# Output projection of the mixing block as seven products of quarters

## What was changed

The merged activations (tokens by inner dimension) and `w_out` (inner dimension by columns) are each cut into four 512x512 quarters. Seven products of quarters, each with four token tiles, four inner tiles and three matmuls of 512 columns, replace the eight that a plain product has. Four sums of weight quarters are made by GpSimd much earlier, after the HGRN window's sums, and put into a DRAM buffer of their own; the sums of activation quarters and all result sums are made by VectorE. `x` is loaded by quarters, one of them into a buffer of its own (`x22`), and added. The query's weights are loaded after two of the late weight splits. The rest of the diff is buffers, shifted counts of semaphores and the helpers `quarter_hi`/`quarter_lo` and `out_weight_hi`/`out_weight_lo`, which are the two halves of a split.

```diff
-            for b0, name in ((B_OUT, "w_out"), (B_Q, "w_q_x"), (B_O, "w_o_x")):
+            w_o = wk("w_out")
+            t2, t1, t4, t3 = [osum_d[i].rearrange("k p n -> p k n") for i in range(4)]
+            for j, src in enumerate((w_o[:, 0:4, 0:HALF], w_o[:, 4:8, 0:HALF], t2, t3)):
+                b = Blk(B_OUT + j)
+                sp.wait_ge(w_lo, b.count(-2))
+                if j == 2:
+                    sp.wait_ge(sum_io, 64)
+                sp.dma_start(wide(raw, b), src).then_inc(w_ld[b.slot], 16)
+            sp.wait_ge(br_done, 16)
+            sp.dma_start(ev[:], t4).then_inc(out_ld[2], 16)
+            for j, src in enumerate((t1, w_o[:, 4:8, HALF:D])):
+                b = Blk(B_OUT + 2 + j)
+                sp.wait_ge(w_lo, b.count())
+                sp.dma_start(wide(raw, b), src).then_inc(out_ld[j], 16)
+            sp.wait_ge(part_lo, PART0 + 2)
+            for b0, name in ((B_Q, "w_q_x"), (B_O, "w_o_x")):
...
+            def out_weights(i):
+
+                for k in range(2):
+                    rows_ = A["w_out"][0][(4 * k + i) * P:(4 * k + i + 1) * P, :]
+                    pool.dma_start(ow[:, i % 2, 2 * k:2 * k + 2], rows_.rearrange("p (h n) -> p h n", h=2)).then_inc(a_ld[i % 2], 16)
+
+            def out_weight_sums(i):
+
+                pool.wait_ge(a_ld[i % 2], 32 * (i // 2 + 1))
+                x11, x12, x21, x22_ = [ow[:, i % 2, n] for n in range(4)]
+                line(pool.tensor_tensor(x22_, x22_, x12, ALU.subtract))
+                line(pool.tensor_tensor(x12, x12, x11, ALU.subtract))
+                line(pool.tensor_tensor(x11, x11, x22_, ALU.add))
+                line(pool.tensor_tensor(x21, x21, x11, ALU.subtract))
+                pool.dma_start(osum_d[:, i].rearrange("q p n -> p q n"), ow[:, i % 2]).then_inc(sum_io, 16)
+                pool.wait_ge(sum_io, 16 * (i + 1))
+
+            pool.wait_ge(s_ev, PRODUCTS * N_HS)
+            out_weights(0)
+            for i in range(4):
+                if i < 3:
+                    out_weights(i + 1)
+                out_weight_sums(i)
...
-            for j in range(4):
-                pool.dma_start(acc[:, :, j * BC:(j + 1) * BC], x[:, j * BC:(j + 1) * BC].rearrange("(t p) n -> p t n", p=P)) \
-                    .then_inc(x_ld[j], 16)
+            def x_quarter(j, dst, r, h):
+
+                pool.dma_start(dst, x[at(r * HALF, HALF), at(h * HALF, HALF)].rearrange("(t p) n -> p t n", p=P)).then_inc(x_ld[j], 16)
+
+            for r, h in ((0, 0), (0, 1), (1, 0)):
+                x_quarter(2 * r + h, acc[:, 4 * r:4 * r + 4, at(h * HALF, HALF)], r, h)
+            x_quarter(3, x22[:], 1, 1)
             pool.wait_ge(br_done, 16)
             pool.dma_start(na["gb"][:], A["norm_x_g"].to_broadcast([P, D])).then_inc(g2_ld, 16)
+            pool.wait_ge(*out_done(4, 3))
             pool.dma_start(kx[:], kxT_d.rearrange("(k p) m -> p k m", p=P)).then_inc(keys_ld, 16)
+            pool.wait_ge(s_ev, OUT_TAKEN + 9)
...
+            act.wait_ge(s_sum, 5)
+            quarter_hi(3, quarter(a_sum, 0, 1), o3_hi[:])
+            for t in range(4):
+                act.wait_ge(*out_done(0, t))
+                signal(act, act.activation(acc[:, 4 + t, HALF:D], ps[:, t], ACT.Copy), ev_done, Blk(B_OUT).unit(t))
+            act.wait_ge(s_sum, 6)
+            quarter_hi(4, o2[:], quarter(a_hi, 0, 0))
+            split_hi(Blk(B_OUT + 2))
+            act.wait_ge(s_sum, 7)
+            quarter_hi(5, quarter(a_raw, 0, 1), o1_hi[:])
+            quarter_hi(6, quarter(a_raw, 1, 1), quarter(a_hi, 1, 1))
+            split_hi(Blk(B_OUT + 3))
+            act.wait_ge(s_sum, 8)
+            quarter_hi(7, quarter(a_sum, 0, 1), quarter(a_hi, 1, 0))
+            act.wait_ge(*out_done(2, 3))
+            act.wait_ge(out_ld[0], 32)
+            out_weight_hi(0, wide(whi, Blk(B_OUT)), wide(raw, Blk(B_OUT)))
+            act.wait_ge(*out_done(3, 3))
+            act.wait_ge(out_ld[1], 32)
+            out_weight_hi(1, wide(whi, Blk(B_OUT + 1)), wide(raw, Blk(B_OUT + 1)))
+            act.wait_ge(*out_done(4, 3))
+            act.wait_ge(out_ld[2], 32)
+            act.wait_ge(op_lo, 3 * KT)
+            out_weight_hi(2, quarter(a_hi, 0, 1), ev[:])
+            split_hi(Blk(B_Q))
...
-                    for k in range(KT - 2):
-                        operand_lo(2 * KT + k, a_hi, a_lo, a_raw)
+                    for k in range(4):
+                        dve.wait_ge(a_ld[k], 80 if k < 2 else 16)
+                    out_sum(5, quarter(a_sum, 0, 1), quarter(a_raw, 0, 0), quarter(a_raw, 0, 1), ALU.subtract)
+                    quarter_lo(0, quarter(a_raw, 0, 0), quarter(a_hi, 0, 0), quarter(a_lo, 0, 0))
...
-            natural_add(B_OUT, 0)
...
+            def out_add(i, *tiles):
+
+                r, h = {0: (0, 0), 1: (0, 0), 2: (1, 1), 3: (1, 1), 4: (1, 1), 5: (0, 1), 6: (1, 0)}[i]
+                for t in tiles:
+                    dve.wait_ge(*out_done(i, t))
+                    if i == 0:
+                        dve.wait_ge(ev_done, Blk(B_OUT).unit(t))
+                    a = acc[:, 4 * r + t, at(h * HALF, HALF)]
+                    signal(dve, dve.tensor_tensor(a, a, ps[:, out_bank(i) + t], ALU.add), *out_taken(i, t))
+                    if i in (2, 5, 6):
+                        dve.sem_inc(ev_done, 1)
+
+            s1_, s3_ = quarter(a_raw, 0, 1), quarter(a_sum, 0, 1)
+            a22, acc12 = quarter(a_raw, 1, 1), acc[:, 0:4, HALF:D]
+            slot0, slot1 = Blk(B_OUT), Blk(B_OUT + 1)
+            out_sum(6, o2[:], a22, s3_, ALU.subtract)
+            out_sum(7, s1_, s1_, a22, ALU.add)
+            dve.wait_ge(x_ld[0], 16)
+            quarter_lo(3, s3_, o3_hi[:], o3_lo[:])
+            out_add(0, 0, 1, 2, 3)
+            quarter_lo(4, o2[:], quarter(a_hi, 0, 0), quarter(a_lo, 0, 0))
+            split_lo(Blk(B_OUT + 2))
+            line(dve.tensor_tensor(s3_, quarter(a_hi, 1, 0), o2[:], ALU.subtract))
+            out_sum(8, s3_, s3_, quarter(a_lo, 1, 0), ALU.add)
+            out_add(1, 0, 1, 2, 3)
+            split_lo(Blk(B_OUT + 3))
+            out_add(2, 0, 1, 2, 3)
+            dve.wait_ge(x_ld[1], 16)
+            line(dve.tensor_tensor(acc12, acc12, acc[:, 4:8, HALF:D], ALU.add))
+            quarter_lo(5, s1_, o1_hi[:], quarter(a_lo, 0, 1))
+            out_weight_lo(0, wide(raw, slot0), wide(whi, slot0), wide(wlo, slot0))
+            out_add(3, 0, 1, 2, 3)
+            quarter_lo(6, a22, quarter(a_hi, 1, 1), quarter(a_lo, 1, 1))
+            quarter_lo(7, s3_, quarter(a_hi, 1, 0), quarter(a_lo, 1, 0))
+            out_weight_lo(1, wide(raw, slot1), wide(whi, slot1), wide(wlo, slot1))
+            c22 = acc[:, 4:8, HALF:D]
+            dve.wait_ge(x_ld[2], 16)
+            line(dve.tensor_tensor(acc[:, 4:8, 0:HALF], acc[:, 4:8, 0:HALF], c22, ALU.add))
+            dve.wait_ge(x_ld[3], 16)
+            line(dve.tensor_tensor(c22, c22, x22[:], ALU.add))
+            for t in range(4):
+                dve.wait_ge(*out_done(4, t))
+                line(dve.tensor_tensor(acc12[:, t], acc12[:, t], ps[:, t], ALU.add))
+            out_add(4, 0, 1, 2, 3)
+            out_weight_lo(2, ev[:], quarter(a_hi, 0, 1), quarter(a_lo, 0, 1))
+            split_lo(Blk(B_Q))
+            out_add(5, 0, 1, 2)
+            norm_mul(10, na)
+            out_add(5, 3)
+            norm_mul(11, na)
+            norm_mul(12, na)
+            for t in range(NT):
+                if t < 4:
+                    out_add(6, t)
+                norm_lo(10 + t, t, a_hi, a_lo)
+                if t in (0, 1, 4, 5, 6):
+                    norm_mul(13 + t - t // 4 * 2, na)
...
-            natural(B_OUT, 2 * KT, 10, (range(KT - 2), range(KT - 2, KT)))
+            def out_pe(i, left, right):
+
+                for t in range(4):
+                    if i == 0:
+                        wait_bank(Blk(B_OUT), t)
+                    elif i >= 2:
+                        pe.wait_ge(*out_taken(i - 2, t))
+                    for k in range(4):
+                        for q, (sw, mw) in enumerate(((0, 0), (0, 1), (1, 0))):
+                            ins = pe.matmul(ps[:, out_bank(i) + t], left[sw][:, k, t * P:(t + 1) * P], right[mw][:, k],
+                                            start=k == 0 and q == 0, stop=k == 3 and q == 2)
+                    if t == 3 and i in OUT_SLOT:
+                        ins.then_inc(unit_done, 4)
+                    else:
+                        ins.then_inc(prod_done, 1)
+                    if i == PRODUCTS - 1:
+                        norm_tr(10 + t, na)
+
+            a11, a21, a12, a22 = [[quarter(t, k, h) for t in opA] for k in range(2) for h in range(2)]
+            slot0, slot1 = [[wide(t, Blk(B_OUT + n)) for t in W] for n in range(2)]
+            pe.wait_ge(w_lo, Blk(B_OUT).count())
+            pe.wait_ge(op_lo, 2 * KT + 1)
+            out_pe(0, a11, slot0)
+            pe.wait_ge(w_lo, Blk(B_OUT + 1).count())
+            pe.wait_ge(op_lo, 2 * KT + 3)
+            out_pe(1, a12, slot1)
```

(121 more changed lines are left out.)

## The computation

```python
        z = rmsnorm(x, norm_mix_g[l])
        proj = z @ w_in[l]
...
        merged = jax.nn.sigmoid(gate_m) * (y_m @ w_branch_m[l]) + jax.nn.sigmoid(gate_h) * (y_h @ w_branch_h[l])
        x = x + merged @ w_out[l]

        u = rmsnorm(x, norm_x_g[l])
...
        q_x = (u @ w_q_x[l]).reshape(bsz, seq, X_HEADS, X_HEAD_DIM)
...
        x = x + att @ w_o_x[l]
...
    return rmsnorm(x, norm_final_g)
```

## The kernel as it stood

| what | value |
|---|---|
| median of 3 runs | 2568.21 us |
| the profiled execution | 2570.34 us, span 2568.6 us |
| TensorE matmul busy | 2537.1 us (99%) |
| VectorE busy | 1641.1 us (64%) |
| ScalarE busy | 914.6 us (36%) |
| GpSimd busy | 751.1 us (29%) |
| granted TensorE clock, mean | 0.998 |
| output projection, first matmul | 1562.42 us |
| query projection, first matmul | 1659.83 us |

### Profiler output for the unedited kernel

How to read it: one execution, slowest core, us unless ns; L and a number is a source line. 1 busy time by engine, 2 the same in 40 slices (tenths; PEclk the granted TensorE clock), 3 DMA queues, 4 the chain that set the end, 5 groups by cost and what they waited for, 6 DMA issues and landing times. The chain is left out here.

```text
span 2568.6 us, 35010 instructions
## 1 busy us (share of the span) xinstructions
PE 2537.1 (99%) x13888; PEld 2198.3 (86%) x13888; DVE 1641.1 (64%) x1839; ACT 914.6 (36%) x1123; POOL 751.1 (29%) x705
## 2 busy tenths in 40 slices
PE   7999999999999999999999999999999999999998
PEld 7888888889999999998888889977898888888887
DVE  5675555338887888866655424433447998887557
ACT  6342222133343333332324422333233443343433
POOL 2033223002111121235552001167412465553001
PEclk9999999999999999999999999999999999999999
DMA  8323333432323323344444536155414233335755
GB/s 284 117 79 125 106 100 130 136 120 92 103 98 108 103 98 115 107 141 159 159 141 160 168 123 213 34 180 194 159 34 147 74 123 116 106 107 181 280 195 180
DMA packets 184194, 346.49 MB, mean 135 GB/s; under 512 B 10235, under 2 KB 113991, under 8 KB 184032
## 3 DMA queue, kind: packets, MB, share of 16 engines
q1 hardware_dynamic: 122560, 152.34, 18.2%
q0 software_dynamic: 32896, 118.44, 13.4%
q10 hardware_dynamic: 28576, 73.47, 7.8%
HBM read 239.00 MB, written 105.22 MB: 134 GB/s over the span
## 5 line engine op out<-in xcount | busy, mean ns | idle before, releaser
L2273 PE MATMUL ps<-whi,a_hi 128*128 128x256 f32 x1024 | 295.2, 288 | 1.2 <-DVE a_lo L2027 1.1
L2273 PE MATMUL ps<-whi,a_lo 128*128 128x256 f32 x1024 | 289.7, 283 | 0.0
L2273 PE MATMUL ps<-wlo,a_hi 128*128 128x256 f32 x1024 | 289.7, 283 | 0.0
L2242 PE MATMUL ps<-a_hi,whi 128*128 128x512 f32 x608 | 248.1, 408 | 0.2 <-DVE a_lo L1589 0.2
L2242 PE MATMUL ps<-a_hi,wlo 128*128 128x512 f32 x608 | 237.3, 390 | 0.0
L2242 PE MATMUL ps<-a_lo,whi 128*128 128x512 f32 x608 | 236.9, 390 | 0.0
L1570 DVE TENSOR_TENSOR wlo<-raw,whi 128x2048 fp32r<-128x2048 f32 x61 | 141.1, 2312 | 135.8 <-ACT whi L946 135.5
L2273 PEld LDWEIGHTS ps<-whi,a_hi 128*128 128x128 f32 x1024 | 196.4, 192 | 1.9 <-DVE a_lo L2027 1.3
L2273 PEld LDWEIGHTS ps<-wlo,a_hi 128*128 128x128 f32 x1024 | 196.6, 192 | 0.3 <-issue 0.2
L2273 PEld LDWEIGHTS ps<-whi,a_lo 128*128 128x128 f32 x1024 | 196.3, 192 | 0.0
L946 ACT ACTIVATE whi<-raw 128x2048 fp32r<-128x2048 f32 x61 | 116.9, 1916 | 196.4 <-PE ps L2273 111.1
(11 more groups left out here) (402 smaller groups left out, 6610.0 us busy)
## 6 DMA issues: line engine op xcount, KB each, us to landing
raw<-in_w_in SPq DMA_DIRECT2D x45, 1024.0 KB, 6.2
raw<-in_w_up SPq DMA_DIRECT2D x22, 1024.0 KB, 5.2
hg_T<-ev ACTq DMA_DIRECT2D x32, 512.0 KB, 3.0
qfb<-hg_T POOLq DMA_DIRECT2D x24, 512.0 KB, 6.8
wd<-in_w_down POOLq DMA_DIRECT2D x44, 256.0 KB, 3.5
down_weight_sums<-wd POOLq DMA_DIRECT2D x22, 512.0 KB, 4.4
hidden_T<-ga ACTq DMA_DIRECT2D x11, 1024.0 KB, 4.0
hidden_sums<-s POOLq DMA_DIRECT2D x10, 1024.0 KB, 4.7
```

The source lines that it names most:

```text
L2242: ins = pe.matmul(ps[:, u], W[sw][:, b.slot, k, c * P:(c + 1) * P], op[mw][:, k, t * HALF:(t + 1) * HALF], start=k == 0 and q == 0, stop=k ...
L2273: ins = pe.matmul(ps[:, u, part * BC:(part + 1) * BC], op[sw][:, k, t * P:(t + 1) * P], W[mw][:, b.slot, k], start=k == 0 and q == 0, stop ...
```

## Expected

TensorE was taken to set the time where the change acts: 16.0 us less work, 9 to 10 left after waits on VectorE, about 1 more lost in staggered transposes, giving 2559.5 us, range 2554.5 to 2565.

## On the chip

Run time stayed within half a per cent, up by 0.24%.

The changed kernel takes 2574.4 us (median of 20 runs, 2571.28 to 2579.58) beside 2567.44 us of the kernel before (20 runs). The ratio is 1.0024, 95% interval 1.0017 to 1.0031: slower by a quarter of a per cent, about 7 us.

A forecast was written before the change was run, and what follows sets the result against it.

The forecast's parts named there:

- GpSimd's 16 sums of weights lie in a stretch where it has little to do, and I count nothing for them: Weight sums made by GpSimd ahead of the output projection: claimed to cost nothing, since GpSimd has little to do there.
- The sum for the seven products: Output projection on TensorE: 336 matmuls take 76.2 us instead of 92.2, 16.0 us less; 9 to 10 left after VectorE waits.
- the third product: Output projection: its split on VectorE is ready near 1586.8 us, the second product ends near 1584.2, so 2.6 us lost.
- the first transpose: Transpose between tiles of the seventh product: waits about 3 us, as last weight splits and sixth product's adds come late.
- the query's start: Start of the query projection, behind the output projection: waits another 1 us for the fourth normalised row tile.
- About 1 more: Staggered transposes behind the query projection's start: small waits take about 1 us more from the gain.
- The way to the other side that was named: VectorE, at twelve more 2.29 us steps, falls behind at nearly every product; with late loads over 17 us, about 2570 us.

## Review

### Why the prediction was wrong

The forecast was 9 us faster (2559.5 us, range 2554.5 to 2565); measured were 7 us slower (2574.4 us beside 2567.44).

**The main cause.** The step that failed was "GpSimd's 16 sums of weights lie in a stretch where it has little to do, and I count nothing for them". GpSimd indeed had nothing to compute there (in the kernel before it shows no operation between 488 and 569 us), but the next thing in its program was a load that others wait for, the gates and queries of the first HGRN head. With the sums (four pieces, each with its loads, four operations and a store) ahead of it, that load was issued at 535 us instead of 486 us. ScalarE and VectorE work off their programs in order and reached the use of that load before the split of the next weight block, which had been in memory since about 494 us. TensorE, which is the bound, waited 10.25 us for the split and ran at a lower clock behind the wait (0.58 granted, mean of 553 to 560 us), 12.6 us in all. Runs show it from both sides. The sums alone, put into the kernel before, cost 13.7 us (2582.15 beside 2568.45 us), which agrees with the 12.6 us within the noise of four runs. With the load issued ahead of the sums the changed kernel took 2560.54 us, with the split ahead of the gates on ScalarE and VectorE 2561.04 us, and with the sums left out 2561.78 us.

The Trainium skill, "TensorE: Matmul & The Clock Gate", the table at its head, calls the queues of ScalarE, VectorE and GpSimd strict FIFO. The trace agrees: on each of the three the work behind the awaited item started only after it, at 535.12 us instead of 486.47 us for GpSimd's load, at 544.77 us instead of 527.63 us for ScalarE's half of the split, and at 551.63 us instead of 534.49 us for VectorE's.

**Contention as the rival.** The sums move 8 MB, and in their stretch the 1 MB weight block took 10.1 us to land instead of 5.0 us. It still lay there for some 50 us before its split. With the split moved ahead of the gates the block took 10.3 us to land and nobody waited for it, so the longer landing cost no time here. The Trainium skill, "Trainium Kernel Development and Optimization", Key Constraints, says that transfers issued by SyncE, ScalarE and GpSimd run on the same 16 DMA engines and interleave; the longer landing agrees with that.

**The sum for the seven products was right.** 336 matmuls of 512 columns instead of 768 of 256 were to save 16.0 us of TensorE, of which waits on VectorE would leave 9 to 10 us up to the query projection. From the projection's first matmul to the query's first it is 97.4 us before and 87.3 us after: 10.1 us. The waits were where they were expected: 1.1 us ahead of the third product (2.6 forecast), 2.77 us at the first transpose (3 forecast), and 0.99 and 0.94 us at the last transpose and the query's start (1 forecast, for the query's start alone). Together that is 5.8 us of waits where 6.6 were forecast; part of the closeness is luck, for the third product waited 1.5 us less than forecast and the last transpose 1 us that was not forecast.

**The waits forecast behind it were too small.** "About 1 more" was counted for the staggered transposes in the query projection. From the query's first matmul to its last such transpose the trace shows 10.62 us before (1670.45 - 1659.83), 14.22 us after (1675.18 - 1660.96) and 12.91 us in the kernel without sums (1662.67 - 1649.76): 3.6 us given back in the changed kernel's execution, 2.3 us without sums. The rows of the changed kernel's timeline show why. Each transpose waits for a scaling by VectorE that now stands behind the split of the tile before, so that transpose (1.09 us), copy (1.02 us), split (1.23 us) and scaling (1.28 us) follow one another, every 4.9 us:

```profile
1670.26 1.09 PE L2480 MATMUL ps<-ident,xn_A 128*128 128x128 f32 x8 [1.09 <-DVE xn_A L1698]
1675.18 1.09 PE L2480 MATMUL ps<-ident,xn_A 128*128 128x128 f32 x8 [1.06 <-DVE xn_A L1698]
...
1671.45 1.02 ACT L1051 ACTIVATE a_hi<-ps 128x1024 fp32r<-128x1024 f32 x1 [3.89 <-PE ps L2480]
...
1672.58 1.23 DVE L1704 TENSOR_TENSOR a_lo<-ps,a_hi 128x1024 fp32r<-128x1024 f32 x1 [2.37 <-ACT a_hi L1051]
1673.84 1.28 DVE L1698 SCALAR_TENSOR_TENSOR xn_A<-acc,rstd,gb_A 128x1024 f32<-128x1024 f32 x1
```

This order costs 2.3 to 2.9 us, read where the granted clock stayed at 1.00: besides the kernel without sums, the one with the split moved shows 12.93 us (1662.85 - 1649.92) and the one with the load issued first 13.47 us (1663.14 - 1649.67), 0.6 us of it one more wait. The other 1.3 us of the changed kernel's execution lie ahead of the first of these transposes, at 1665.40 us, 4.44 us behind the query's first matmul instead of 3.08 us without sums, and go with a lower granted clock, 0.59 between 1661 and 1663 us and 0.56 between 1663 and 1665 us. Why the clock fell in that execution and not in the one without sums, whose waits ahead of that stretch were as long, is open. With the sums repaired the seven products are worth 7 to 8 us (ratios 0.997 to 0.9978), near the forecast.

**The way to the other side that was named** was VectorE falling behind at nearly every product, together with late loads, which would give about 2570 us. VectorE was busy nearly throughout the projection (81.8 of 87.4 us in the kernel without sums), but it cost TensorE the waits above and no more. The measured slowdown came by another way.

### What to carry to other kernels

Ask of an idle engine not whether it computes, but what its next instruction is and who waits for it: added work delays everything behind it in that program, transfers above all, and that delay passes through every in-order program that meets the late item ahead of something urgent. Put work that fills a gap behind the next transfer that others need, with its buffer clear of that transfer's target, or move the urgent item ahead in the programs that meet it; here either one was worth about 13 us (ratios to the kernel before of 0.997 and 0.9975, instead of 1.0024).

### What the runs showed of the hardware

TensorE's wait of 10.25 us cost more than its length. Behind it the matmuls of 512 columns followed each other every 0.43 us (554.57, 555.00) instead of 0.2267 us; the granted clock, which fell during the wait, was 0.50 (1.2 GHz) between 555 and 558 us, while matmuls ran without a wait, and 1.00 (2.4 GHz) from 559 us. This lost 2.4 us besides the wait. Between 553 and 560 us, the first of which still belongs to the wait, 16 matmuls ran, where 33 ran in the kernel that did not wait. The Trainium skill, "TensorE: Matmul & The Clock Gate", Part 1, gives 1.2 GHz for an idle array and 2.4 GHz for a busy one; the two spacings, 0.2267 and 0.43 us, nearly one to two, agree.
